# First tiles of cross attention and feed-forward placed over memory left by the parts in front, two tiles projected ahead of the wait for all engines

**Profile.** How to read it: one execution, slowest core, us unless ns; L and a number is a source line. 1 busy time by engine, 2 the same in 40 slices (tenths; PEclk the granted TensorE clock), 3 DMA queues, 4 the chain that set the end, 5 groups by cost and what they waited for, 6 DMA issues and landing times.

```text
span 1856.0 us, 28804 instructions; the slowest of 8 cores (1838.7 to 1856.0 us)
## 1 busy us (share of the span) xinstructions
PE 1477.1 (80%) x8940; PEld 805.5 (43%) x8940; DVE 817.9 (44%) x1614; ACT 613.5 (33%) x1211; POOL 480.7 (26%) x685
## 2 busy tenths in 40 slices
PE   0368897789778878988477777776449999999997
PEld 0235454445445445555244435433214444555453
DVE  0446656765676666665235353634113031223140
ACT  1334344333444343333145444433313031213130
POOL 1122223332432233223233434350510101101101
PEclk9869899999999999999688889987769999999999
DMA  9720224222332333356750724485599101111100
GB/s 187 189 83 19 86 93 83 49 86 93 61 60 92 99 60 55 103 115 123 190 120 12 149 90 81 136 132 119 91 212 168 64 27 44 65 40 46 63 24 34
DMA packets 105771, 169.13 MB, mean 91 GB/s; under 512 B 7636, under 2 KB 59860, under 8 KB 105624
## 3 DMA queue, kind: packets, MB, share of 16 engines
q0 software_dynamic: 36496, 61.94, 21.6%
q1 hardware_dynamic: 69128, 105.36, 17.7%
HBM read 182.54 MB, written 46.66 MB: 123 GB/s over the span
## 4 chain that ended last, share of the span: by engine, by line
PE 56%; DVE 11%; issue 10%; DMA 9%; ACT 6%; POOL 4%; POOLq 1%; SPq 1%; DVEq 1%; ACTq 0%
PE ps L451 15%; PE ps L2019 13%; PE ps L2031 13%; PE ps L1384 4%; DMA xscr<-t 2%; PE ps L1414 2%; PE ps L456 2%; ACT t L713 1%; DVE t L868 1%; DVE t L980 1%; DMA t<-xp 1%; DMA t<-c_sin 1%; PE ps L1369 1%; DMA t<-mscr 1%; PE ps L582 1%
## 5 line engine op out<-in xcount | busy, mean ns | idle before, releaser
L451 PE MATMUL ps<-t 128*128 128x256 bf16 (+1 forms) x2720 | 459.3, 322 | 14.7 <-DVE t L920 6.4
L451 PEld LDWEIGHTS ps<-t 128*128 128x128 bf16 x2720 | 263.7, 100 | 175.2 <-issue 52.4
L2019 PE MATMUL ps<-t 128*128 128x384 bf16 (+1 forms) x1280 | 238.7, 350 | 26.3 <-DMA t<-hscr 26.3
L2031 PE MATMUL ps<-t 128*128 128x512 bf16 x1088 | 235.6, 379 | 0.0
L1108 POOL TENSOR_SCALAR t<-t 128x1 f32<-128x1 f32 (+1 forms) x140 | 29.8, 213 | 707.7 <-ACT t L2052 399.8
L2019 PEld LDWEIGHTS ps<-t 128*128 128x128 bf16 x1280 | 125.8, 98 | 138.6 <-issue 29.8
L2065 DVE SCALAR_TENSOR_TENSOR t<-ps,t 128x384 bf16<-128x384 f32 (+1 forms) x160 | 97.5, 611 | 152.2 <-ACT t L2047 152.2
L2031 PEld LDWEIGHTS ps<-t 128*128 128x128 bf16 x1088 | 106.5, 98 | 128.0
L1162 POOL TENSOR_TENSOR t<-t 128x512 f32<-128x512 f32 x64 | 82.3, 1287 | 305.7 <-DVE t L922 305.4
L780 ACT ACTIVATE t<-ps 128x512 f32<-128x512 f32 x136 | 80.5, 592 | 204.6 <-PE ps L451 201.4
L2047 ACT ACTIVATE t<-ps 128x384 bf16<-128x384 f32 (+1 forms) x160 | 85.3, 533 | 180.9 <-PE ps L2019 113.4
(11 more groups left out here) (160 smaller groups left out, 1914.5 us busy)
## 6 DMA issues: line engine op xcount, KB each, us to landing
t<-xp SPq DMA_DIRECT2D x32, 512.0 KB, 5.8
t<-w_inh POOLq DMA_DIRECT2D x8, 2048.0 KB, 18.4
xscr<-t SPq DMA_DIRECT2D x17, 512.0 KB, 5.3
t<-xscr SPq DMA_DIRECT2D x17, 512.0 KB, 3.7
t<-sgla SPq DMA_DIRECT2D x16, 512.0 KB, 7.5
oglas<-t SPq DMA_DIRECT2D x16, 512.0 KB, 3.0
t<-sret SPq DMA_DIRECT2D x16, 512.0 KB, 7.6
orets<-t SPq DMA_DIRECT2D x16, 512.0 KB, 3.1
```

What stands on the lines that cost most here:

```text
L451: mm = pe.matmul(out=bank(b)[:, off:off + w], lhsT=m.hT[:, k, c0 + i * 128:c0 + (i + 1) * 128], rhs=sl[:, k, w0:w0 + w], start=(k == 0), s ...
L2019: mm = pe.matmul(out=bank(r % 4)[:, 0:nt].rearrange("p (i t) -> p i t", i=T), lhsT=w[:, k, (f % 4) * 128:(f % 4) * 128 + 128], rhs=t3.hT[: ...
L2031: mm = pe.matmul(out=PSD[2 + n % 2][:, hf * 512:(hf + 1) * 512], lhsT=t3.uT[:, f, i * 128:(i + 1) * 128], rhs=w_dn_piece(f // 4)[:, f % 4, ...
```

**Old kernel.**

| what | value |
|---|---|
| time, median of 3 runs | 1857.67 us (1856.9 to 1863.59) |
| the profiled execution: its time, its span | 1857.58 us, 1856.0 us |
| spans of the eight cores | 1838.7 to 1856.0 us |
| TensorE busy | 1477.1 us, 80% of the span |
| GpSimd's DMA queue (software_dynamic) | 61.94 MB, 21.6% of 16 DMA engines |
| SyncE's DMA queue (hardware_dynamic) | 105.36 MB, 17.7% of 16 DMA engines |
| 885 to 904 us: TensorE busy, granted clock, DMA share | 0.67 us, 0.50, 0.84 |
| 904 to 923 us: the same | 13.41 us, 0.72, 0.99 |
| 1342 to 1374 us: the same | 2.22 us, 0.50, 0.94 |
| 1374 to 1436 us: the same | 62.00 us, 0.96, 1.02 |

**Task.**

```python
def layer(x, ...):
    m = mixer_block(rmsnorm(x, g_pre_mix), ...)      # merged @ w_mix_out is its last step
    x = x + rmsnorm(m, g_post_mix)
    x = x + rmsnorm(cross_attn(rmsnorm(x, g_pre_xa), mem_k, mem_v, w_xq, w_xo), g_post_xa)
    hf = rmsnorm(x, g_pre_ffn)
    return x + rmsnorm(jnp.square(jax.nn.relu(hf @ w_up)) @ w_down, g_post_ffn)
```

**Patch.** The parts of `Phases.end` become callable alone: `done` (drain and raise) and `others` (wait for the four others). TensorE and VectorE call `done` at the end of the mixer, and `others` only after some work of the tail: TensorE after the transposes of three tiles and the projection of two, VectorE after three copies of transposed tiles. SyncE issues the first two merged tiles, the gain, the sample residual and the first prompt residual in the mixer, ahead of the last merged stores, and the third merged tile behind them. GpSimd loads the prompt keys ahead of the weights `w_xo`. In the tail, SyncE loads the first four `hscr` tiles into `t3.hT` ahead of its last stores; `t3.hT` now lies where `t2.m` and `t2.mT` are. The feed-forward's first three residual tiles are loaded after half of the first `up`.

```diff
-    def end(self, engine, e, n):
+    def done(self, engine, e, n):
         engine.drain().then_inc(*self.of[e].up(n))
+    def others(self, engine, e, n):
         for o in self.of:
             if o != e:
                 engine.wait_ge(*self.of[o](n))
+    def end(self, engine, e, n):
+        self.done(engine, e, n)
+        self.others(engine, e, n)
...
     def pool_mixer(pool):
...
         pool.wait_ge(*p_c(*_chunks_of(UNITS[-1])[-1]))
+        for hf in range(2):
+            pool.wait_ge(*st_kv[hf]("MK", 1))
+        load_kv(pool, 0)
         load_w(pool, 12)
...
     def sp_mixer(sp):
...
+            if u is None:
+                sp.wait_ge(*p_c(*_chunks_of(w)[-1]))
+                sp.wait_ge(*p_c("z", 3, 4))
+                sp.wait_ge(*a_eb((3, "G", 3), 1))
+                for hf in range(2):
+                    sp.wait_ge(*st_kv[hf]("MV", 1))
+                sp.wait_ge(*st_m[2]((3, "R", 4)))
+                sp.wait_ge(*st_m[0]((3, "R", 0)))
+                load_m(sp, MORD[0])
+                load_m(sp, MORD[1])
+                sp.dma_start(out=t2.gpost["g_post_mix"][:], in_=row(gvec["g_post_mix"], 0, D)).then_inc(*ld_t.dma("mix"))
+                sp.dma_start(out=t2.xs[:], in_=xin(16)).then_inc(*ld_xs.dma("all"))
+                load_r(sp, (0, 0))
...
+        load_m(sp, MORD[2])
         for a in "GR":
             sp.wait_ge(*st_fin[a](3))
...
     def pe_tail(pe):
...
         pe.wait_ge(*ld_w[2](10))
+        last = UNITS[-1]
+        for hf in range(2):
+            pe.wait_ge(*out_read(last, hf))
         merged_t(MORD[0])
         merged_t(MORD[1])
+        for c in CHUNKS[-4:]:
+            pe.wait_ge(*drained(c))
+        pe.wait_ge(*d_AT(last))
         mo(MORD[0])
         merged_t(MORD[2])
         mo(MORD[1])
+        phase.others(pe, "pe", 1)
         merged_t(MORD[3])
         mo(MORD[2])
...
     def dve_tail(dve):
...
         merged_t(t1)
+        phase.others(dve, "dve", 1)
         post("h", s)
...
     def sp_tail(sp):
...
-        load_m(MORD[0])
-        load_m(MORD[1])
-        sp.dma_start(out=t2.gpost["g_post_mix"][:], in_=row(gvec["g_post_mix"], 0, D)).then_inc(*ld_t.dma("mix"))
-        sp.dma_start(out=t2.xs[:], in_=xin(16)).then_inc(*ld_xs.dma("all"))
-        load_x((0, 0))
         for i in range(2, 5):
-            load_m(MORD[i])
-            load_x((0, i - 1))
+            if i > 2:
+                load_m(sp, MORD[i])
+            load_r(sp, (0, i - 1))
...
         for b in range(4):
+            if b == 3:
+                for n in (2, 3):
+                    sp.wait_ge(*st_h[n % 2](FORD[n]))
+                sp.wait_ge(*p_mm("mo", 3, 3))
+                load_h(sp, 0)
...
     def sp_ffn(sp):
...
-        load_h(0)
         sp.dma_start(out=t3.g[:], in_=row(gvec["g_post_ffn"], 0, D)).then_inc(*ld_t.dma("ffn"))
+        sp.wait_ge(*p_up(0, FS[15]))
         for n in range(3):
             load_x(n)
...
     def tensor(pe):
         pe_mixer(pe)
-        phase.end(pe, "pe", 1)
+        phase.done(pe, "pe", 1)
...
     def vector(dve):
         dve_mixer(dve)
-        phase.end(dve, "dve", 1)
+        phase.done(dve, "dve", 1)
```

More of the change, by code:

```diff
@@ L276, in emit @@
         t2.KTs = [ms([128, 8, 256], BF16) for _ in range(2)]
+        t2.m = [ms([128, D], BF16) for _ in range(2)]
+        t2.mT = [ms([128, 8, 128], BF16) for _ in range(2)]
+        t2.gpost = {"g_post_mix": ms([128, D], F32)}
+        t2.xs = ms([128, D], F32)
+        t2.x = [ms([128, D], F32) for _ in range(8)]
         t2.KV += [ms([128, 2, D], BF16) for _ in range(NKV - 4)]
@@ L279, in emit @@
         t2.Vp = ms([128, 2, D], BF16)
-        t2.x = [ms([128, D], F32) for _ in range(8)]
-        t2.m = [ms([128, D], BF16) for _ in range(2)]
-        t2.mT = [ms([128, 8, 128], BF16) for _ in range(2)]
         t2.tmp = [ms([128, D], F32) for _ in range(2)]
@@ L289, in emit @@
         t2.hf = [ms([128, 8, 128], BF16) for _ in range(2)]
-        t2.gpost = {n: ms([128, D], F32) for n in ("g_post_mix", "g_post_xa")}
+        t2.gpost["g_post_xa"] = ms([128, D], F32)
         t2.mx = ms([128, 12], F32)
@@ L294, in emit @@
         t2.Zq = [ms([128, 8, 128], BF16) for _ in range(NZ)]
-        t2.xs = ms([128, D], F32)
         t2.qTs = ms([128, 8, 128], BF16)
@@ L304, in emit @@
         UP0 = ms([128, 3, 8, 512], BF16)
+        t3.hT = ms([128, 4, 8, 128], BF16)
         t3.DN = ms([128, 7, 4, D], BF16)
         t3.uT = ms([128, 32, 512], BF16)
-        t3.hT = ms([128, 4, 8, 128], BF16)
         t3.x = [ms([128, D], F32) for _ in range(3)]
@@ L423, in gal_of, with k_seqs, v_seqs, tn @@
         return gal_rows(j, n)[:, 0:512] if j < 4 else gal_rows(j, n)[:, 512:640]
+    TILES = [(b, i) for b in range(5) for i in range(ntile(b))]
+    ST = (4, 0)
+    MORD = [ST] + TILES[:16]
+    FORD = TILES[:15] + [ST, (3, 3)]
+    SEQ_K = [(0, 1, 2), (3, 4, 5), (6, 7), ()]
+    SEQ_V = [[(0, 1, 2), (3, 4, 5), (6, 7), ()], [(8, 9, 10, 11), (12, 13, 14, 15), (), ()]]
+    def k_seqs(b, i):
+        return [8 * b + j for j in SEQ_K[i]] if b < 2 else []
+    def v_seqs(b, i):
+        return SEQ_V[b - 2][i] if b >= 2 else ()
+    def tn(t):
+        return 4 * t[0] + t[1]
     def pe_chunk(pe, c):
@@ L1076, in load_w, with load_kv @@
         pool.dma_start(out=W[:, slot, :, :], in_=src.rearrange("(k p) n -> p k n", p=128)).then_inc(*ld_w[slot].dma(n))
+    def load_kv(pool, n):
+        if n >= NKV:
+            r = n - NKV
+            pool.wait_ge(*(p_tr("k", r - 1, 1) if r < 17 else p_pv("s", r - 17)))
+        src = omk.ap() if n == 0 else (cmk.ap()[n - 1] if n < 17 else cmv.ap()[n - 17])
+        pool.dma_start(out=t2.KV[n % NKV][:], in_=src.rearrange("(c p) n -> p c n", p=128)).then_inc(*ld_kv[n % NKV].dma(n))
     def pool_mixer(pool):
@@ L1202, in pool_period, with load_m, load_r @@
             midcum(pool, u[0] + 1)
+    def load_m(sp, t):
+        n = MORD.index(t)
+        if n >= 2:
+            sp.wait_ge(*p_tr("m", *MORD[n - 2]))
+        sp.dma_start(out=t2.m[n % 2][:], in_=mscr.ap()[tn(t)]).then_inc(*ld_m[n % 2].dma(t))
+    def load_r(sp, t):
+        n = tn(t)
+        if n >= 8:
+            sp.wait_ge(*st_x[n % 8](n - 8))
+            sp.wait_ge(*a_xn("f", *TILES[n - 8]))
+        sp.dma_start(out=t2.x[n % 8][:], in_=xin(n)).then_inc(*ld_r[n % 8].dma(t))
     def sp_mixer(sp):
@@ L1295, in sp_mixer @@
             sp.wait_ge(*st_S[q](SAMPLES[-1]))
[L1298 to L1314, removed]
     def xo_order(b):
@@ L1861, in pool_tail @@
     def pool_tail(pool):
[L1862 to L1867, removed]
         def load_up(f):
@@ L1899, in mask_q @@
             pool.tensor_copy(out=z[:, :, 8 * j:8 * j + 8], in_=t2.qTs[:, :, 8 * j:8 * j + 8]).then_inc(*g_z.up(j))
-        load_kv(0)
         pool.dma_start(out=t2.Vp[:], in_=omv.ap().rearrange("(c p) n -> p c n", p=128)).then_inc(*ld_v.dma("all"))
@@ L1906, in pool_tail @@
         for n in range(1, NKV):
-            load_kv(n)
+            load_kv(pool, n)
         pool.wait_ge(*a_xq(4, 0))
@@ L1927, in after_out @@
             while loaded[0] < min(top, 33):
-                load_kv(loaded[0])
+                load_kv(pool, loaded[0])
                 loaded[0] += 1
@@ L1946, in pool_tail, with load_h @@
             tiles("f", xo_order(b), after_out)
-    def sp_tail(sp):
[L1949 to L1960, removed]
+    FB = [(0, 4), (4, 4), (8, 3), (11, 3), (14, 3)]
+    FS = [4 * p + r for p in (3, 4, 5, 6, 0, 1, 2, 7) for r in range(4)]
+    def load_h(sp, b):
+        if b:
+            sp.wait_ge(*p_up(b - 1, FS[31]))
+        n0, T = FB[b]
+        for i in range(T):
+            sp.dma_start(out=t3.hT[:, i, :, :], in_=hscr.ap()[n0 + i]).then_inc(*ld_h.dma(b))
+    def sp_tail(sp):
         def store(t):
@@ L1980, in sp_tail @@
         for b in range(4):
+            if b == 3:
[3 more added lines that the diff above has]
+                load_h(sp, 0)
             if b < 3:
-                load_m((b + 1, 0))
-                load_m((b + 1, 1))
+                load_m(sp, (b + 1, 0))
+                load_m(sp, (b + 1, 1))
             for i in range(4):
@@ L1987, in sp_tail @@
                 if b < 3:
-                    load_x((b + 1, i))
+                    load_r(sp, (b + 1, i))
             if b < 3:
-                load_m((b + 1, 2))
-                load_m((b + 1, 3))
+                load_m(sp, (b + 1, 2))
+                load_m(sp, (b + 1, 3))
         for t in xo_order(3):
@@ L1998, in sp_tail @@
             sp.wait_ge(*st_h[FORD.index(t) % 2](t))
-    FB = [(0, 4), (4, 4), (8, 3), (11, 3), (14, 3)]
-    FS = [4 * p + r for p in (3, 4, 5, 6, 0, 1, 2, 7) for r in range(4)]
     def pe_ffn(pe):
@@ L2089, in load_x @@
             sp.dma_start(out=t3.x[n % 3][:], in_=xscr.ap()[n]).then_inc(*ld_x2[n % 3].dma(n))
[L2091 to L2096, removed]
         def store(n):
@@ L2107, in sp_ffn @@
             if b < 4:
-                load_h(b + 1)
+                load_h(sp, b + 1)
             n0, T = FB[b]
```

**Estimate beforehand.** It took the kernel around both borders to be bound by DMA landings ahead of TensorE, not by TensorE. Gains of 14 and 8 us, 22 us in sum, took 1857.7 down to about 1836 us, range 1827 to 1847 us.

**After the run.** New time over old: 0.9968, so close to no change.

The changed kernel takes 1853.51 us (median of 14 executions, 1850.14 at the lowest), the kernel before 1861.3 us (median of 14). The ratio is 0.9968, 95% interval 0.9954 to 0.9981: 0.32% faster, about 6 us. The forecast was 1836 us, 22 us less than before. Executions in which one die ran at a lower clock are left out of the ratio.

What follows compares the result with a forecast made beforehand.

Steps and rivals of the forecast that it cites:

- both terms: The two forecast gains: 14 us at the first border, 8 us at the second, 22 us in sum.
- First border, forecast 14 us: Mixer to cross attention: early loads leave the path, fifth residual add starts near 926 in place of 942.25 us; 14 us counted.
- The chain behind the meeting: First border: sum of squares, rstd, post and residual add; first add at 905 to 907 us, then one per 4.9 us.
- the meeting would stay near 899 us: First border: the meeting of all engines does not move, because the last merged store stays before it.
- The discount of 2 us: First border: 16 us counted as 14, since the moved loads share the DMA engines with the last store and `w_xo`.
- Second border, forecast 8 us: Border to the feed-forward: about 11.5 us of waiting for `hscr` saved, about 4 us given back to `down` weights; 8 us counted.
- The wait for `hscr`: Second border: TensorE no longer waits 10.22 us for `hscr` after the meeting, about 11.5 us with the issues.
- the counterweight: First `down` in the feed-forward: TensorE asks for the last weights at about 1426, they land near 1431; about 4 us back.
- the relief of the DMA engines: Stretch up to the last `down` weights: only 1 MB leaves it, some 3 us, so they land near 1431, not 1434.
- The forecast's own case for the other side: Early 2 MB delay last store some 12 us, moving the meeting; `down` weights take all second gain; near 1863 us; slower 0.03.

**Why the prediction was wrong.**

It forecast 1836 us, 22 us less; measured were about 6 us less (0.9968). The direction was right, both terms were too large, and each failed in what it assumed of the DMA engines.

**Main cause.** At each border a wait for one transfer was taken off TensorE's path, but another transfer, already in flight, then set the end. At the border from mixer to cross attention that was the load of `w_xo`, 2048 KB in GpSimd's queue, which nothing needs before the first query projection. GpSimd's drain held the meeting, where all engines wait for each other, until `w_xo` had landed, and the loads issued early made it land later. With this load alone moved behind the meeting, the kernel took 1842.68 us (0.9886 of the kernel before in place of 0.9968). At the border to the feed-forward it was the `down` weights: with half of their loads left out the kernel took 1846.62 us (0.9913), and with that border put back to its old order 1856.5 us (0.9965), the same within the intervals as with it changed.

**First border, forecast 14 us, measured 7.0.** The chain behind the meeting was read rightly: sum of squares, rstd, post and residual add, 4.9 us a tile. From the meeting to the first query projection the time fell from 51.6 to 35.4 us, 16.2 us less, and the forecast had 16 before its discount. The step that failed is that the meeting would stay near 899 us "because the store itself stays". It moved from 13.9 to 23.1 us behind the last mixer matmul and took 9.2 us back. Two things show how. The early loads (2.5 MB: two merged tiles, gain, two residual tiles, prompt keys) filled the DMA engines from 870 to 904 us (share 1.05 and 1.06 on the slowest core, 0.75 and 0.84 before), and in them `w_xo` took 25.2 us to land in place of 16.4 (mean of 8 cores) and the last merged stores 10.9 in place of 7.3. And GpSimd's drain waited for `w_xo`: the meeting came 0.79 to 0.80 us after its landing on every core. With the drain taken out the meeting came 1.3 to 4.0 us before that landing, 20.6 us behind the last mixer matmul, and was set by the late stores. The discount of 2 us for "the moved loads share the DMA engines" named the right cause, without working out the sum of bytes in front of the meeting. The forecast had read the store as the only thing waited for. In the kernel before it did set the meeting (0.65 us after its landing on all eight cores), but `w_xo` landed only 0.2 to 0.6 us ahead of it and went unseen. With `w_xo` out of the way the border gave 19.0 us, from 65.5 to 46.5 us between the last mixer matmul and the first query projection, more than the 14 forecast.

The Trainium skill, "DMA: Bandwidth & Descriptors", section "Queues, rings and completion order", states that a DMA engine takes turns between its queues, packet by packet. These runs fit it, though they do not show the single turns: a store of 128 KB in SyncE's queue landed in 2.1 us with `w_xo` out of the way and in 12.2 us beside it, on the slowest core of each run.

**Second border, forecast 8 us, measured nothing that the whole times resolve.** The wait for `hscr` did go: from the last query projection to the first `up` matmul the time fell from 105.0 to 94.9 us, 10.1 us less, where the forecast had 11.5. The forecast named the counterweight too, the `down` weights, and gave them back 4 us (its own times, 1431 against 1426 us, give 5); they took 8.6 (472.1 to 480.7 us from the first `up` to the last `down` matmul): 6.8 us of stops, the rest behind them, where the clock had fallen to its lower level. The step that failed is the relief of the DMA engines, put at 3 us because "only 1 MB has left that stretch". Hardly anything left it. The first block's `hscr` (1 MB) was now loaded ahead, but `up` ended 10 us sooner, and SyncE then loaded the next block's `hscr`, again 1 MB, while `down` weights were still on their way. From the issue of the last `up` piece behind the meeting to the landing of the last `down` piece SyncE's queue moved 3.38 MB before and 3.14 after, and that took 70.0 us before and 69.8 after (means of eight cores): a relief of 0.2 us. Counted from that issue, the third `down` piece landed 8.5 us sooner than before, the fifth, behind the residual loads that the change puts into `up`, 3.6, and the last, behind the next block's `hscr`, 0.2. So `up` ended 10 us sooner against weights that came no sooner. The remaining 1.4 us of the gain went into the time from the first to the last query projection (314.5 to 315.9 us), which is within the spread of the cores.

The forecast's own case for the other side, early loads that delay the last store and with it the meeting, and `down` weights that take back the second gain, came close to what happened, with the store in place of `w_xo`; it had a chance of 0.03. Both counterweights came, 9.2 and 8.6 us; the kernel still became faster because of the 16.2 us gained behind the meeting and the 10.1 us ahead of `up`.

What the runs leave open is how the delay of `w_xo` divides between the prompt keys put in front of it in its own queue and the 2 MB beside it in SyncE's. That the residual loads and the next block's `hscr` keep the last `down` weights late is read from the traces; no run held them back.

**What to carry to other kernels.**

Before taking a load off the path to a meeting of engines, list every transfer that is in flight there, with its landing: where two land within a microsecond, removing the one that the chain names buys a microsecond. Loads moved ahead of a meeting pay in full only if the DMA engines have room for them in front of it; a load that is needed late belongs behind the meeting, and here that one move was worth more than the whole change. A wait in front of a long stage is worth only as much as the slack of the transfers which that stage itself waits for. In counting them, add the loads that an earlier end of the stage lets start sooner.

**What the runs showed of the hardware.**

A drain of GpSimd did not end before the load that its own queue had in flight had landed: the meeting followed the landing of `w_xo` by 0.79 to 0.80 us on eight cores, and left it when the drain was removed. The profile shows the drain itself for 0.72 us and the time behind it only as "issue" (19.47 us). SyncE's drain did not do so: with GpSimd's drain gone, SyncE went on 0.7 to 2.2 us before the third merged tile, in its own queue, had landed.
